# Two modulation blocks take their bias from transferred rows, added by VectorE, in place of one-hot products on TensorE

## The chip, the cores and the metric

The kernel runs on one core of a Trainium2 chip. The metric is the device time of one execution in microseconds (us), given as the median of several runs. The engines are named as in the profile: PE (TensorE, matrix products), DVE (VectorE), ACT (ScalarE), POOL (GpSimd) and SP (SyncE, here only a queue that issues transfers).

## The reference

One inference step of a two-layer network on 384 tokens (128 of context, 256 latent) of width 1024, all in float32. Each layer has two halves; both take a shift, a scale and a gate, for context and latent tokens apart, from a modulation:

```python
def modulation(cond, w_mod, b_mod):
    m = jax.nn.silu(cond) @ w_mod + b_mod
    return jnp.split(m[:, None, :], 6, axis=-1)
```

`cond` is one vector for the context and one for the latent tokens, so `m` is two rows of 6144 numbers. In the first half, `h = x * (1 + scale1) + shift1` is projected to the inputs of three groups of heads (neighbourhood attention, retention, differential attention), their outputs are concatenated, projected, gated and normalised. In the second half, `h = x * (1 + scale2) + shift2` goes through a mixture of 32 experts, two for each token, and is gated and normalised again.

## The kernel before, in words

The tokens lie in three tiles of 128 rows, the channels in eight chunks of 128. For each layer the program runs a *front* (projection, attention, retention), the output projection, a router, and then 16 pairs of experts. All weights stream from HBM through 13 places of 1 MB in a ring and eight more places that are borrowed from other buffers when these are free. SP issues the loads in a fixed order, and each waits until the place has been released by its last reader; so PE's progress sets when loads start.

The order of the front is one list, `FRONT`, written by `front_order()` (from line 231). Each engine walks through this same list and does its own part of each entry. An entry "job" is one product on PE into a PSUM bank and one drain of the bank by ACT or DVE, as a table says.

The 6144 columns of `m` are three blocks of 2048. Block 0 (shift1, scale1) is computed early, by `early_mods`. Blocks 1 and 2 (gate1, shift2 and scale2, gate2) are eight "mod" jobs each, one for each chunk of channels, and fill PE's time between the steps of retention: four ahead of "states", then two, two, three, three and two, with the scores and outputs of the three tiles between them. A mod job is four products (line 1050): each takes the two conditioning vectors (padded to 32 columns) against 512 columns of the weights, and writes its own 32 partitions of the bank. So row 32g+k of the bank holds columns 512g to 512g+511 of conditioning k; eight rows are of use.

The bias is added on PE (lines 1052 to 1060): beside one of the eight chunks, eight products with a one-hot column pick the rows of the bias out of a table `brow` and add them into the same bank. After the eighth job ACT copies the bank to SBUF, to `modrow_l` (line 1781). SP then stores the eight rows to HBM (`store_rows`, line 877) and reads them back to all partitions (`load_rows`, line 866); DVE needs them in the second half of the stage (line 2606). Block 2's load comes ahead of the first expert loads on SP's queue.

`modrow_l` lies where the attention heads keep their exponentials, so it is free only after the last head.

On DVE, the retention entries are: the states (lines 2096 to 2100), the decayed scores of a tile (2110), and its sum and normalisation (2119 or 2123 to 2128, then 2131 to 2136). On POOL: `power` and the rest of the normalisation (2729, 2815 to 2819). On PE: states 1152, scores 1169, outputs 1183 and 1191; then the output projection, line 1300 for the channels that need no transpose and 1308 for the others, with the transposes at line 1288 (`mix_T`). The transposes of tile 0 reuse the banks of the mod jobs and wait until ACT and DVE have done all drains of the front (lines 1282 and 1283). Line 1326 turns the router's input.

The names in the profile: `ps` is PSUM, `ring` and `arena` hold weights and most tiles, `small`, `tables` and `bias` hold constants and, later, weights.

Of the kernel before, what the change touches and what calls it, by code (L numbers as in the profile page):

```python
# [230 lines left out]
def front_order():  # L231
# [19 lines left out]

    def mod(b, ch):
        jobs.append(("mod", b, ch))
        drains.append("act" if ch == CH - 1 else None)
        banks.append(8 - b)
        order.append(("job", len(jobs) - 1))

# [207 lines left out]
def build(nc, x_prompt, x_sample, c, cache_na_k, cache_na_v, state_ret, cache_diff_k, cache_diff_v, c_ctx,  # L465
# [12 lines left out]
    with ExitStack() as ctx:  # L478
# [183 lines left out]
        small_in, bias_in = signal("small_in", 16 * N_SMALL), signal("bias_in", 32 + 64)  # L662
        rows_in = signal("rows_in", 16 * 8)
        late_ready, late_copied = signal("late_ready", 2), signal("late_copied", 2)
        diff_out, results_out = signal("diff_out", 32), signal("results_out", 16 * 4)
        h2_stored = signal("h2_stored", 16 * (TILES + 1))
        xr_in = [signal(f"xr_in{i}", 16 * len(range(2 - i, PAIRS, 2))) for i in range(2)]
# [9 lines left out]
        rope_done = signal("rope_done", 2)  # L677

        bias_masked = signal("bias_masked", 4)
        lg_a, lg_b, lg_c = signal("decay_abs", 1), signal("decay_soft", 2), signal("decay_log", 1)  # L680
        dec_exponent, tables_ready = signal("dec_exponent", 1), signal("tables_ready", 9)
        kdec_scaled = signal("kdec_scaled", 1)
        lam_dot = signal("lam_dot", 1)
        lam_exp, lam_ready = signal("lam_exp", 1), signal("lam_ready", 1)
# [351 lines left out]
        def _(pe):  # L1036
# [8 lines left out]
            def mod_slice(bank, l, b, ch, weights):  # L1045

                for g in range(4):
                    mm = pe.matmul(ps[32 * g:32 * g + 32, bank, 0:512], cond[:, ch, :], weights[:, 512 * g:512 * g + 512],  # L1050
                                   start=(ch == 0), stop=(ch == CH - 1))
                if ch == (BIAS_STEP if l == 0 and b == 0 else 0):
                    if l == 0 and b == 0:
                        pe.wait_ge(const_in.sem, 32)
                    for g in range(4):
                        for h in range(2):
                            r, n = ((l * MOD_BLOCKS + b) * 4 + g) * 2 + h, brow.shape[0]
                            mm = pe.matmul(ps[32 * g:32 * g + 32, bank, 256 * h:256 * h + 256],
                                           kc[0:n, K_ID + r:K_ID + r + 1].to_broadcast([n, 32]), brow[:, :],
                                           start=False, stop=False)  # L1060
                return mm
# [681 lines left out]
        def _(act):  # L1743
# [8 lines left out]
            def tables(l, part):  # L1752

                if part == 0:
                    act.wait_ge(lg_a.sem, lg_a.at(l, 1))
                    act.activation(lg[:, 1], lg[:, 0], ACT.Exp, scale=-1.0).then_inc(lg_b.sem, 1)
                    act.wait_ge(lg_b.sem, lg_b.at(l, 1))
                    act.activation(lg[:, 2], lg[:, 1], ACT.Ln, bias=ones[:, 0:1]).then_inc(lg_b.sem, 1)
                elif part == 1:
                    act.wait_ge(lg_c.sem, lg_c.at(l, 1))  # L1760
                    for a, (qc, kcol) in enumerate(((K_IP1, K_127J), (K_128I, K_J))):
                        act.activation(qdec[:, a, :], lg[:, 3, a, :], ACT.Exp, scale=kc[:, qc:qc + 1])\
                            .then_inc(tables_ready.sem, 1)
                        act.activation(kdec[:, a, :], lg[:, 3, a, :], ACT.Exp, scale=kc[:, kcol:kcol + 1])\
                            .then_inc(tables_ready.sem, 1)
                        for b in range(2):
                            hp = slice(64 * b, 64 * b + 64)
                            act.activation(cdec[hp, a, :], lg[hp, 3, a, b::2], ACT.Exp, scale=float(P))\
                                .then_inc(tables_ready.sem, 1)
                elif part == 2:  # L1770
                    act.wait_ge(dec_exponent.sem, dec_exponent.at(l, 1))
                    act.activation(decay[:, :, :], decay[:, :, :], ACT.Exp).then_inc(tables_ready.sem, 1)

            def drain_job(l, j):
                if DRAIN[j] != "act":
                    return
                kind, what, where = JOBS[j]
                act.wait_ge(job_ready.sem, job_ready.at(l, j + 1))
                bank = ps[:, BANK[j], :]
                if kind == "mod":  # L1780
                    act.activation(modrow_l[what - 1], bank, ACT.Copy).then_inc(job_act.sem, 1)
                elif kind == "xT":
                    if what == 0 and where == 0:
                        act.wait_ge(early_done.sem, early_done.at(l, 2))
                    k, cols = min(what, 1), slice(what * P, (what + 1) * P)
                    for i in range(4):
                        ch = 4 * where + i
                        ins = act.activation(hT[:, ch, cols], bank[:, i * P:(i + 1) * P], ACT.Identity,  # L1788
                                             bias=modc[:, 0, ch, k:k + 1], scale=modc[:, 1, ch, k:k + 1])
                    ins.then_inc(job_act.sem, 1)  # L1790
                else:
                    n, dst = drain_to(kind, what, where)
                    act.activation(dst, job_view(j, n, dst), ACT.Copy, scale=RET_SCALE if kind == "rkT" else 1.0)\  # L1793
                        .then_inc(job_act.sem, 1)
# [203 lines left out]
        def _(dve):  # L1998
# [7 lines left out]
            def drain_job(l, j):  # L2006
# [7 lines left out]
                if kind == "xT":  # L2014
                    k, cols = min(what, 1), slice(what * P, (what + 1) * P)
                    for i in range(4):
                        ch = 4 * where + i
                        ins = dve.tensor_scalar(hT[:, ch, cols], bank[:, i * P:(i + 1) * P],
                                                modc[:, 1, ch, k:k + 1], modc[:, 0, ch, k:k + 1], ALU.mult, ALU.add)
                    ins.then_inc(job_dve.sem, 1)  # L2020
                else:
                    n, dst = drain_to(kind, what, where)
                    dve.tensor_copy(dst, job_view(j, n, dst)).then_inc(job_dve.sem, 1)
# [10 lines left out]
            def tables(l, part, chain):  # L2034

                if part == 0:
                    chain.link(dve.tensor_scalar(lg[:, 0], dec[:, :, :], -1.0, None, ALU.mult))
                    dve.tensor_tensor(lg[:, 0], lg[:, 0], dec[:, :, :], ALU.max).then_inc(lg_a.sem, 1)
                elif part == 1:
                    dve.wait_ge(lg_b.sem, lg_b.at(l, 2))  # L2040
                    chain.link(dve.tensor_scalar(lg[:, 3], dec[:, :, :], 0.0, None, ALU.min))
                    dve.tensor_tensor(lg[:, 3], lg[:, 3], lg[:, 2], ALU.subtract).then_inc(lg_c.sem, 1)
                elif part == 2:
                    dve.wait_ge(lg_c.sem, lg_c.at(l, 1))
                    if l == 0:
                        dve.wait_ge(rows_zeroed.sem, 16 * ZERO_STEPS)
                    for h in range(RET_HEADS):
# [2 lines left out]
                    for h in range(RET_HEADS):  # L2050
                        ins = dve.scalar_tensor_tensor(decay[:, h, :], kc[:, K_B:K_B + P], lg[:, 3, 1, h:h + 1],
                                                       decay[:, h, :], ALU.mult, ALU.add)
                    ins.then_inc(dec_exponent.sem, 1)
                else:
                    dve.wait_ge(tables_ready.sem, tables_ready.at(l, 9))
                    dve.tensor_scalar(kdec[:, :, :], kdec[:, :, :], RET_SCALE, None, ALU.mult).then_inc(kdec_scaled.sem, 1)
# [635 lines left out]
        def _(pool):  # L2692
# [76 lines left out]
            for l in range(DEPTH):  # L2769
# [30 lines left out]
                wait_drained(pool, l, JOB_NO["nkc", 0, None], JOB_NO["pN", 6, 0], JOB_NO["pN", 7, 0])  # L2800
                store(new_na_k[0, one].rearrange("o p h d -> (o p) (h d)"), nkc, results_out)
                store(new_na_v[0, one].rearrange("o p h d -> (o p) (h d)"), pn[:, 0, C_NV:C_NV + NA_W], results_out)
                wait_alone(pool, state_done, state_done.at(l, 1))
                for b in range(2):
                    store(new_ret_state[0, one, :, b::2].rearrange("o a h k v -> k (o a) h v"),
# [84 lines left out]
```

## Time and profile before

| what | us |
|---|---|
| median of three runs | 1090.65 |
| lowest, highest | 1088.41, 1091.98 |
| span of the profiled execution | 1085.6 |
| median less that span | 5.05 |
| PE busy | 1033.9 (95% of the span) |
| DVE busy | 428.1 (39%) |
| ACT busy | 233.2 (21%) |
| POOL busy | 184.7 (17%) |

The profile gives the span from the first to the last instruction and no other time for that execution, so 5.05 is the difference between a median and one span. A busy PE is not PE at its peak, since products overlap. Each product of float32 shows as two PE rows. The two layers take about half of the span each; the retention stage of layer 0 lies at 227 to 260 us, that of layer 1 at 747 to 780.

### The profile page before, as it was taken

How to read it: one execution, taken by the hardware profiler on the slowest of the kernel's cores; microseconds unless marked ns; L12 is line 12 of the kernel's file. 1: busy time of each engine (PE TensorE's matmuls, PEld its weight loads, DVE VectorE, ACT ScalarE, POOL GpSimd, SP SyncE). 2: the span in 40 equal slices, each digit the busy share in tenths (PEclk: the TensorE clock that was granted, in tenths of full speed). 3: DMA queues.
4: the chain of work that ended last, by engine and by line, in shares of the span. 5: the costliest groups of instructions: out<-in, count | busy, mean ns of one | idle time of the engine just before them, and what ended most of it. 6: DMA issues, size and time to landing. Idle time of an engine off the chain costs nothing.

```text
span 1085.6 us, 16580 instructions
## 1 busy us (share of the span) xinstructions
PE 1033.9 (95%) x6604; PEld 685.8 (63%) x6605; DVE 428.1 (39%) x1034; ACT 233.2 (21%) x562; POOL 184.7 (17%) x190
## 2 busy tenths in 40 slices
PE   8999999999999999999989999999999999998885
PEld 2766877547866665555548577774787666655442
DVE  0034556225874221131164454542587622113117
ACT  0322325120021111111232332432001111111123
POOL 0122502005011111111111200200501111111112
PEclk9999999999989999999999999999999999999998
DMA  8995932698999999999989922226897999999984
GB/s 353 281 291 118 355 144 93 259 372 300 377 357 389 417 420 418 418 418 417 402 286 300 285 78 78 92 84 231 285 423 305 399 418 419 418 418 418 419 354 168
DMA packets 101682, 338.63 MB, mean 312 GB/s; under 512 B 20220, under 2 KB 61260, under 8 KB 69476
## 3 DMA queue, kind: packets, MB, share of 16 engines
q1 hardware_dynamic: 87456, 309.31, 74.0%
q0 software_dynamic: 13280, 25.08, 7.1%
q10 hardware_dynamic: 868, 3.15, 0.7%
q8 instruction: 54, 0.88, 0.3%
q14 instruction: 24, 0.20, 0.0%
HBM read 333.60 MB, written 28.25 MB: 333 GB/s over the span
## 4 chain that ended last, share of the span: by engine, by line
PE 76%; DMA 11%; SPq 7%; DVE 3%; ACT 1%; issue 1%; DVEq 0%; POOLq 0%; ACTq 0%
PE ps L1119 17%; PE ps L1446 14%; PE ps L1112 9%; SPq L959 7%; PE ps L1469 7%; PE ps L1308 5%; PE ps L1050 4%; PE ps L1300 3%; DMA tables<-in_exp_w_down 3%; DMA ring<-in_exp_w_up 3%; DMA arena<-in_exp_w_up 3%; PE ps L1415 2%; DMA ring<-in_w_mod 2%; PE ps L1407 2%; PE ps L1256 1%; PE ps L1232 1%
## 5 line engine op out<-in xcount | busy, mean ns | idle before, releaser
L1119 PE MATMUL ps<-ring,arena 128*128 128x256 f32 x864 | 194.0, 381 | 1.2 <-ACT arena L1788 1.2
L1446 PE MATMUL ps<-ring,arena 128*64 128x256 f32 x1264 | 182.0, 384 | 4.0 <-DMA ring<-in_exp_w_up 2.7
L1119 PEld LDWEIGHTS ps<-ring,arena 128*128 128x128 f32 x864 | 161.4, 190 | 25.3 <-issue 4.7
L1446 PEld LDWEIGHTS ps<-ring,arena 128*64 128x64 f32 x1264 | 111.8, 138 | 51.6 <-issue 7.8
L1112 PE MATMUL ps<-arena,ring 128*128 128x384 f32 x288 | 96.9, 490 | 0.2 <-ACT arena L1793 0.2
L1446 PE MATMUL ps<-arena 128*64 128x256 f32 x528 | 91.1, 381 | 0.1
L1469 PE MATMUL ps<-ring,arena 128*64 128x512 f32 x304 | 79.9, 596 | 4.5 <-DMA ring<-in_exp_w_down 3.6
L2430 DVE TENSOR_TENSOR arena<-arena,ps 128x256 f32<-128x256 f32 x32 | 13.5, 421 | 174.5 <-ACT arena L1863 174.5
L2736 POOL DMA_INDIRECT arena<-token_rows,arena x30 | 30.9, 1029 | 284.6 <-PE ps L1415 215.0
L1112 PEld LDWEIGHTS ps<-arena,ring 128*128 128x128 f32 x288 | 53.3, 190 | 36.1 <-issue 1.8
L2421 DVE COPY arena<-ps 128x512 f32<-128x512 f32 x32 | 22.1, 692 | 117.6 <-PE ps L1415 117.6
L1446 PEld LDWEIGHTS ps<-arena 128*64 128x64 f32 x528 | 54.5, 137 | 16.4 <-issue 1.2
L1793 ACT ACTIVATE arena<-ps 128x256 f32<-128x256 f32 (+1 forms) x62 | 25.9, 425 | 150.5 <-PE ps L1119 94.5
L1863 ACT ACTIVATE arena<-ps 128x256 f32<-128x256 f32 x32 | 12.3, 384 | 203.8 <-PE ps L1446 203.8
L1308 PE MATMUL ps<-ring,arena 128*128 128x256 f32 x240 | 53.9, 380 | 0.0
L1469 PEld LDWEIGHTS ps<-ring,arena 128*64 128x64 f32 x304 | 24.2, 137 | 41.0 <-issue 38.5
L1050 PE MATMUL ps<-ring,cond 128*32 128x512 f32 x368 | 45.2, 599 | 4.5 <-DMA ring<-in_w_mod 3.3
L1308 PEld LDWEIGHTS ps<-ring,arena 128*128 128x128 f32 x240 | 45.1, 190 | 5.9
L1469 PE MATMUL ps<-arena 128*64 128x512 f32 x104 | 45.3, 614 | 3.2 <-DMA bias<-in_exp_w_down 2.2
L1415 PEld LDWEIGHTS ps<-kc,arena 128*128 128x128 f32 x256 | 31.1, 195 | 24.5 <-issue 23.1
L1852 ACT ACTIVATE arena<-ps 128x512 f32<-128x512 f32 x32 | 19.1, 597 | 118.1 <-PE ps L1415 118.0
L2741 POOL DMA_INDIRECT expert_rows<-arena x30 | 31.3, 1042 | 72.0 <-DVE arena L2437 46.0
(327 smaller groups left out, 1473.6 us busy)
## 6 DMA issues: line engine op xcount, KB each, us to landing
ring<-in_w_mod SPq DMA_DIRECT2D x46, 1024.0 KB, 7.7
ring<-in_exp_w_gate SPq DMA_DIRECT2D x44, 1024.0 KB, 23.0
ring<-in_exp_w_down SPq DMA_DIRECT2D x39, 1024.0 KB, 23.0
ring<-in_exp_w_up SPq DMA_DIRECT2D x37, 1024.0 KB, 20.9
ring<-in_w_in SPq DMA_DIRECT2D x24, 1024.0 KB, 11.9
arena<-in_exp_w_up SPq DMA_DIRECT2D x19, 1024.0 KB, 23.0
arena<-in_exp_w_gate SPq DMA_DIRECT2D x14, 1024.0 KB, 20.7
arena<-in_exp_w_down SPq DMA_DIRECT2D x13, 1024.0 KB, 28.6
```

What stands on the lines that cost most here:

```text
L959: sp.dma_start(dst, src).then_inc(ring_full[place].sem, 16)
L1050: mm = pe.matmul(ps[32 * g:32 * g + 32, bank, 0:512], cond[:, ch, :], weights[:, 512 * g:512 * g + 512], start=(ch == 0), stop=(ch == CH - 1))
L1112: mm = pe.matmul(out[:, 0:TOKENS], w[:, ch, :], hT[:, ch, :], start=(ch == 0), stop=(ch == CH - 1))
L1119: mm = pe.matmul(out[:, 0:w], hT[:, ch, where * P:(where + 1) * P], unit(l, name)[:, ch, 0:w], start=(ch == 0), stop=(ch == CH - 1))
L1300: pe.matmul(ps[:, 2 * t + u // 2, (u % 2) * UCOL:(u % 2 + 1) * UCOL], mixed(ch, t), unit(l, name)[:, ch, :], start=(ch == 0 and u % 2 == 0 ...
L1308: mm = pe.matmul(ps[:, 2 * t + u // 2, (u % 2) * UCOL:(u % 2 + 1) * UCOL], mixed(ch, t), unit(l, ("wout", u))[:, ch, :], start=False, stop ...
L1415: mm = pe.transpose(ps[:, bank, k * P:(k + 1) * P], src[:, 4 * b + k::CH], ident)
L1446: mm = pe.matmul(ps[64 * w:64 * w + 64, i % 2, kind * FF:(kind + 1) * FF], xgT[:, ch, w * SLOTS:(w + 1) * SLOTS], weights[:, ch * FF:(ch + ...
L1469: mm = pe.matmul(ps[64 * w:64 * w + 64, 5 + n, :], hidT[i % 2][:, j, 64 * w:64 * w + 64], weights[:, j * D + n * 512:j * D + (n + 1) * 512 ...
L1793: act.activation(dst, job_view(j, n, dst), ACT.Copy, scale=RET_SCALE if kind == "rkT" else 1.0)\
L2736: pool.indirect_dma_start(xr[i % 2], None, h2d, bass.IndirectOffsetOnAxis(ap=idxu[:, 2 * i + 1:2 * i + 2], axis=0), bounds_check=TOKENS, o ...
L2741: pool.indirect_dma_start(rows, bass.IndirectOffsetOnAxis(ap=idxu[:, 2 * i:2 * i + 1], axis=0), result_rows(i), None, bounds_check=ROWS - ...
```

## The change

Blocks 1 and 2 no longer get their bias on PE. POOL issues four transfers for each layer (two blocks, two conditionings) that lay the bias from HBM into the eight useful rows of `modrow_l`, once the last head's values are computed. The bank is drained by DVE, not ACT, with an add of what lies in `modrow_l`. Block 0 keeps its one-hot products. Three signals of another step are merged into one, with the same order of counts; one of the three pairs of lines is shown.

```diff
     def mod(b, ch):
         jobs.append(("mod", b, ch))
-        drains.append("act" if ch == CH - 1 else None)
+        drains.append("dve" if ch == CH - 1 else None)
...
+        mod_bias_in = signal("mod_bias_in", 16 * 2 * (MOD_BLOCKS - 1))
...
-        lg_a, lg_b, lg_c = signal("decay_abs", 1), signal("decay_soft", 2), signal("decay_log", 1)
-        dec_exponent, tables_ready = signal("dec_exponent", 1), signal("tables_ready", 9)
+        decay_input, lg_b = signal("decay_input", 3), signal("decay_soft", 2)
+        tables_ready = signal("tables_ready", 9)
...
-                if ch == (BIAS_STEP if l == 0 and b == 0 else 0):
-                    if l == 0 and b == 0:
+                if b == 0 and ch == (BIAS_STEP if l == 0 else 0):
+                    if l == 0:
                         pe.wait_ge(const_in.sem, 32)
...
-                    act.wait_ge(lg_a.sem, lg_a.at(l, 1))
+                    act.wait_ge(decay_input.sem, decay_input.at(l, 1))
...
-                if kind == "mod":
-                    act.activation(modrow_l[what - 1], bank, ACT.Copy).then_inc(job_act.sem, 1)
-                elif kind == "xT":
+                if kind == "xT":
...
+                elif kind == "mod":
+                    dve.wait_ge(mod_bias_in.sem, mod_bias_in.at(l, mod_bias_in.step))
+                    dve.tensor_tensor(modrow_l[what - 1], bank, modrow_l[what - 1], ALU.add).then_inc(job_dve.sem, 1)
...
+                wait_alone(pool, head_ready, head_ready.at(l, N_ATT))
+                for b in range(1, MOD_BLOCKS):
+                    for k in range(2):
+                        pool.dma_start(modrow_l[b - 1][k::32, :],
+                                       b_mod[l, b * MOD_W:(b + 1) * MOD_W].rearrange("(g n) -> g n", g=4))\
+                            .then_inc(mod_bias_in.sem, 16)
                 wait_alone(pool, state_done, state_done.at(l, 1))
```

The places where this moves instructions are on DVE and POOL. On DVE, at the end of the retention stage of layer 0, the rows before are these (a name in brackets is a signal that the row waits for: `dve_link` is the step before on DVE itself, `rows_in` the rows that SP loads back):

```order
L2131 TENSOR_REDUCE norm_s<-arena 128x6 [waits ret_done]
L2132 TENSOR_SCALAR norm_s<-norm_s 128x6 [waits dve_link]
L2133 TENSOR_TENSOR arena<-arena,norm_s 128x384 [waits dve_link]
L2134 TENSOR_TENSOR arena<-arena 128x384 [waits dve_link]
L2135 TENSOR_REDUCE norm_s<-arena 128x6 [waits dve_link]
L2136 TENSOR_SCALAR norm_s<-norm_s 128x6 [waits dve_link]
L2606 SCALAR_TENSOR_TENSOR arena<-ring 128x1024 [waits rows_in]
```

and in the changed kernel, where the lines have other numbers, these:

```order
L2133 TENSOR_REDUCE norm_s<-arena 128x6 [waits ret_done]
L2134 TENSOR_SCALAR norm_s<-norm_s 128x6 [waits dve_link]
L2135 TENSOR_TENSOR arena<-arena,norm_s 128x384 [waits dve_link]
L2136 TENSOR_TENSOR arena<-arena 128x384 [waits dve_link]
L2137 TENSOR_REDUCE norm_s<-arena 128x6 [waits dve_link]
L2138 TENSOR_SCALAR norm_s<-norm_s 128x6 [waits dve_link]
L2022 TENSOR_TENSOR arena<-ps,arena 128x512 [waits mod_bias_in,job_ready]
L2608 SCALAR_TENSOR_TENSOR arena<-ring 128x1024 [waits rows_in]
```

The drain of block 2 (L2022) is a new row behind the normalisation of the last tile. The drain of block 1, the same instruction, stands earlier, between the decayed scores of tile 0 and those of tile 1:

```order
L2112 TENSOR_TENSOR arena<-ps,tables 128x3x128 [waits sct_ready,state_done]
L2112 TENSOR_TENSOR arena<-ps,tables 128x3x128
L2022 TENSOR_TENSOR arena<-ps,arena 128x512 [waits mod_bias_in,job_ready]
L2112 TENSOR_TENSOR arena<-ps,tables 128x3x128 [waits sct_ready]
L2121 COPY arena<-ps 128x384 [waits ret_ready]
```

Before, the rows of the two tiles followed each other there. On POOL the same stretch in the changed kernel, from the stores of the new keys and values to the first step of the normalisation:

```order
L2727 DMA out_2<-arena 128x384 [waits job_dve,job_act]
L2727 DMA out_3<-arena 128x384
L2808 DMA arena<-in_b_mod 4x512 [waits head_ready]
L2808 DMA arena<-in_b_mod 4x512 x3
L2727 DMA out_4<-arena 64x6x64 [waits state_done]
L2731 TENSOR_TENSOR norm_s<-norm_s,kc 128x6 [waits ret_var]
```

The four rows of L2808 are new, with a wait of their own ahead; the others stood in this order before.

## Rows read from the trace of the kernel before

**Rows 1.** The chain that ended last, share of the span by engine.

```profile
PE 76%; DMA 11%; SPq 7%; DVE 3%; ACT 1%; issue 1%; DVEq 0%; POOLq 0%; ACTq 0%
```

**Rows 2.** Timeline of PE, layer 0: start, us, engine, line, operation, [idle before].

```profile
211.07 0.44 PE L1256 MATMUL ps<-arena 128*64 128x128 f32 x4
...
242.06 1.09 PE L1058 MATMUL ps<-brow,kc 48*32 48x256 f32 x16
243.07 1.92 PE L1050 MATMUL ps<-ring,cond 128*32 128x512 f32 x16
...
258.99 0.71 PE L1288 MATMUL ps<-kc,arena 128*128 128x128 f32 x5
...
285.67 1.04 PE L1326 MATMUL ps<-kc,arena 128*128 128x128 f32 x8
```

**Rows 3.** Timeline of DVE, layer 0, retention to the router's input.

```profile
237.04 1.02 DVE L2110 TENSOR_TENSOR arena<-ps,tables 128x384 f32<-128x384 f32 x2 [1.18 <-PE ps L1169]
239.70 1.02 DVE L2110 TENSOR_TENSOR arena<-ps,tables 128x384 f32<-128x384 f32 x2 [1.63 <-PE ps L1169]
...
250.07 0.56 DVE L2127 TENSOR_TENSOR arena<-arena 128x384 f32<-128x384 f32 x1
...
255.75 0.97 DVE L2127 TENSOR_TENSOR arena<-arena 128x384 f32<-128x384 f32 x1
...
261.17 0.17 DVE L2136 TENSOR_SCALAR norm_s<-norm_s 128x6 f32<-128x6 f32 x1
268.17 1.22 DVE L2606 SCALAR_TENSOR_TENSOR arena<-ring 128x1024 f32<-128x1024 f32 x1 [6.83 <-DMA ring<-mod_rows]
...
281.68 1.29 DVE L2269 SCALAR_TENSOR_TENSOR arena<-arena,ln_s,ring 128x1024 f32<-128x1024 f32 x1 [0.53 <-POOL ln_s L2729]
...
285.87 0.69 DVE L2278 TENSOR_TENSOR arena<-ps,bias 128x512 f32<-128x512 f32 x1 [0.39 <-PE ps L1308]
```

**Rows 4.** Timeline of ACT, layer 0: the two drains.

```profile
238.85 0.60 ACT L1781 ACTIVATE arena<-ps 128x512 f32<-128x512 f32 x1 [8.38 <-PE ps L1050]
256.43 0.60 ACT L1781 ACTIVATE arena<-ps 128x512 f32<-128x512 f32 x1 [16.99 <-PE ps L1050]
```

**Rows 5.** Timeline of POOL, layer 0.

```profile
236.48 1.37 POOL L2725 DMA_DIRECT2D out<-arena  x2 [64.43 <-DVE arena L2100]
...
249.07 1.01 POOL L2819 TENSOR_TENSOR arena<-arena 128x384 f32<-128x384 f32 x1
```

**Rows 6.** Transfers at 230 to 300 us: issues, KB each, median us to landing.

```profile
out<-arena POOLq DMA_DIRECT2D x2, 96.0 KB, 5.8
```

**Rows 7.** Timeline of SP's queue, layer 0.

```profile
257.06 1.03 SPq L877 DMA_DIRECT2D mod_rows<-arena  x2
259.90 1.75 SPq L866 DMA_DIRECT2D ring<-mod_rows  x4
...
300.41 0.33 SPq L959 DMA_DIRECT2D ring<-in_exp_w_gate  x1
```

**Rows 8.** Stretches: length, busy us (rows) by engine, PE clock, transfer share, GB/s.

```profile
295.00:300.00 5.00, 5.00 (x26) 4.41 (x26) 3.63 (x6) 0.00 (x0) 1.39 (x1) 1.00 0.14 61
510.00:520.00 10.00, 10.00 (x76) 5.60 (x74) 1.71 (x3) 1.75 (x4) 1.00 (x1) 1.00 1.02 417
```

**Rows 9.** Timeline of PE and of DVE, layer 1: transposes, last norm row.

```profile
778.96 0.71 PE L1288 MATMUL ps<-kc,arena 128*128 128x128 f32 x5
...
781.14 0.17 DVE L2136 TENSOR_SCALAR norm_s<-norm_s 128x6 f32<-128x6 f32 x1
```

**Rows 10.** Timeline of PE late in layer 1: two of its stops.

```profile
1003.53 3.65 PE L1469 MATMUL ps<-ring,arena 128*64 128x512 f32 x16 [2.30 <-DMA ring<-in_exp_w_down]
...
1035.05 0.61 PE L1469 MATMUL ps<-small,arena 128*64 128x512 f32 x1 [2.07 <-DMA arena<-in_exp_w_down]
```

**Rows 11.** Stretches behind these two stops, columns as in rows 8.

```profile
1003.50:1008.50 5.00, 4.97 (x28) 2.65 (x29) 0.19 (x1) 0.64 (x2) 0.00 (x0) 1.00 1.02 421
...
1035.00:1040.00 5.00, 4.95 (x16) 1.79 (x16) 0.00 (x0) 0.00 (x0) 0.00 (x0) 0.66 1.01 419
```

More of the change, by code:

```diff
@@ L1759, in tables @@
                 elif part == 1:
-                    act.wait_ge(lg_c.sem, lg_c.at(l, 1))
+                    act.wait_ge(decay_input.sem, decay_input.at(l, 2))
                     for a, (qc, kcol) in enumerate(((K_IP1, K_127J), (K_128I, K_J))):
@@ L1770, in tables @@
                 elif part == 2:
-                    act.wait_ge(dec_exponent.sem, dec_exponent.at(l, 1))
+                    act.wait_ge(decay_input.sem, decay_input.at(l, 3))
                     act.activation(decay[:, :, :], decay[:, :, :], ACT.Exp).then_inc(tables_ready.sem, 1)
@@ L2037, in tables @@
                     chain.link(dve.tensor_scalar(lg[:, 0], dec[:, :, :], -1.0, None, ALU.mult))
-                    dve.tensor_tensor(lg[:, 0], lg[:, 0], dec[:, :, :], ALU.max).then_inc(lg_a.sem, 1)
+                    dve.tensor_tensor(lg[:, 0], lg[:, 0], dec[:, :, :], ALU.max).then_inc(decay_input.sem, 1)
                 elif part == 1:
@@ L2041, in tables @@
                     chain.link(dve.tensor_scalar(lg[:, 3], dec[:, :, :], 0.0, None, ALU.min))
-                    dve.tensor_tensor(lg[:, 3], lg[:, 3], lg[:, 2], ALU.subtract).then_inc(lg_c.sem, 1)
+                    dve.tensor_tensor(lg[:, 3], lg[:, 3], lg[:, 2], ALU.subtract).then_inc(decay_input.sem, 1)
                 elif part == 2:
-                    dve.wait_ge(lg_c.sem, lg_c.at(l, 1))
+                    dve.wait_ge(decay_input.sem, decay_input.at(l, 2))
                     if l == 0:
@@ L2052, in tables @@
                                                        decay[:, h, :], ALU.mult, ALU.add)
-                    ins.then_inc(dec_exponent.sem, 1)
+                    ins.then_inc(decay_input.sem, 1)
                 else:
```

## The prediction

> **What bounds the kernel now.** I read first the chain of work that ended last [rows 1]: 76% of the span is TensorE (PE), 11% waits for transfers, 3% VectorE (DVE). Then the PE timeline of the retention stage of layer 0, where two of the four removed groups lie [rows 2]: from the mod products to the router turn PE rows follow each other without an idle mark, so here a microsecond taken from PE, or added ahead of it, is a microsecond of the end, if what comes later lets it through. Then DVE and ScalarE (ACT) in the same stretch [rows 3, 4], POOL and the transfer queue [rows 5 to 7], and the transfer share by stretch [rows 8], to see whether a shift of PE there reaches the end.
>
> It does. The end of a layer is set by transfers: their share is 1.02 at 510 to 520 us. But they are not one unbroken stream from the retention stage on. At 295 to 300 us the share is 0.14 [rows 8], and the load that ends this gap is issued at 300.41 [rows 7], when PE has used a part of the output weights. So the full stream of expert weights starts at PE's time; when PE is later, the stream is later and so is the layer's end. I pass shifts of PE at 260 us on in full.
>
> **The change part by part.**
>
> *Removed from PE.* One group of eight one-hot products (16 rows, two for each product) starts at 242.06 and the next row at 243.07: 1.01 us [rows 2]. There are four such groups, two in each layer, all on PE's unbroken path: 2.02 us for each layer, 4.04 in all. Whatever DVE does for PE here starts from PE's own products, so it moves along. One group lies ahead of the retention states, one behind the output of tile 0: what lies between moves by 1.01, what follows by 2.02.
>
> *First drain moved to DVE (block 1).* ACT drained it at 238.85 [rows 4]; in the new kernel the bank is ready 1.01 earlier, at 237.84. DVE has then finished the decayed scores of tile 0 (237.04 + 1.02 - 1.01 = 237.05, rows 3). The add is new; the nearest row is a DVE tensor_tensor of 128x512 with one operand in PSUM and one in SBUF, 0.69 us (285.87, rows 3), so it ends at 238.53. The next DVE row, the scores of tile 1, moves from 239.70 to 238.69. The add fits before it: cost 0, with 0.16 us of cover. Bounds of the add: 0.56 us (128x384, at 250.07) and 1.22 (128x1024, at 268.17); with the upper one DVE is 0.4 us late here, with the lower one 0. I take the row of the same width.
>
> *Second drain moved to DVE (block 2).* This is the term that decides. ACT was free and drained this bank at 256.43 to 257.03 [rows 4]. DVE is not free: by the order of the new kernel the add stands behind the whole normalisation of tile 2, whose last row is at 261.17 and lasts 0.17 [rows 3]. All of that moves 2.02 earlier: 261.34 - 2.02 = 259.32. The add then takes 0.69 (0.56 to 1.22) and about 0.1 for its start and the signal: 260.1. PE's transposes of tile 0 (L1288, at 258.99, rows 2) wait for every drain of both engines. Their own predecessors would be done at 258.99 - 2.02 = 256.97. So PE saves 2.02 us and then stands still for 3.1: net 1.1 us later. Layer 1 is alike: 781.14 + 0.17 - 2.02 + 0.8 = 780.1 against 778.96, 1.1 later [rows 9]. For both layers: +2.2.
>
> *POOL beside DVE.* POOL's rows for tile 0 follow the part that moves by 1.01, DVE's addition for tile 1 the part that moves by 2.02. POOL's last row of tile 0, at 249.07, comes to 248.06 to 249.07; DVE's addition of two SBUF operands (0.56 us alone) comes to just there. Next to a POOL row the same instruction took 0.97 at 255.75 [rows 3, 5]. The delay is 0 if DVE starts first, 0.4 as in that row, or 0.9 if it waits out the whole POOL row; DVE's chain to the second drain carries it. I take 0.4 for each layer: +0.8.
>
> *Clock.* What I price separately is what a stop of 3.1 us does to PE's clock. PE waited 2.30 us before 1003.53 [rows 10] and kept the full clock behind it [rows 11]; it waited 2.07 us before 1035.05, and the granted clock was 0.66 over 1035 to 1040 [rows 11], that is, half rate (1.2 in place of 2.4 GHz) for (1 - 0.66) / 0.5 x 5 = 3.4 us, which costs 1.7 us of work. So a stop of two microseconds may or may not bring a fall; at 3.1 us, longer than both, I give each layer 0.6. Ends: 0 and 1.7 for each layer. The matmuls behind the stop are dense and on the path, nothing covers them. I take one fall in the two layers, less a little that lies inside the stop: +1.6. The Trainium skill, "TensorE: Matmul & The Clock Gate", Part 1, says that the throttled rate is the default and activity releases it; by that rule a stop of this length would cost a fall in both layers, and the sum below would be 6.3 in place of 4.6. The trace agrees only in part: one of the two stops brought a fall.
>
> *Added transfers.* Eight transfers of 8 KB (four for each layer) on POOL's queue, behind the last attention head. POOL waits there for DVE 64.43 us anyway [rows 5], and issuing two stores takes it 1.37 us, so four take 2.7, well inside. A POOL transfer of this stretch lands in a median of 5.8 us [rows 6]. The last head's values on PE (211.07, rows 2) end before 212 us, and the first add is due at 237.84: 25 us for 2.7 + 5.8, hidden, cost 0. From a landing of 23 us on it would show (a rival below). Behind them on POOL is only the store of the states, which waits longer.
>
> *What is queued behind the later drain.* The transfer queue waits for it: mod rows to memory at 257.06, back as rows at 259.90 [rows 7], read by DVE at 268.17 [rows 3]. All this comes 3.1 us later at most. DVE's rows end in the first router input at 281.68 + 1.29 = 282.97, at most 286.1 in the new kernel; PE comes for it at 285.67 + 1.5 (the two terms above) = 287.2 [rows 2, 3]. Cover 1.1 us: cost 0; if half of the lateness were added elsewhere, 0.5. The first expert loads also start 3.1 later, but they end in the gap at 295 to 300 [rows 8]. ACT gains two times 0.60 us for which nobody waits. The signals that were merged keep their counts' order: 0.
>
> *Sum.* -4.04 removed, +6.2 of stops (two of 3.1), +0.8, +1.6: 1085.6 becomes 1090.2 us of span. The profiled execution shows a span only; the median of the runs, 1090.65, is 5.05 above it, which I leave as it is: 1090.65 + 4.6 = 1095.2.
>
> **The rivals.**
> 1. *The stops are absorbed* (no change, 1090.65; at most +1). Mechanism: the expert stream sets the end, and the DVE steps after 300 us, not PE, release its last early load. For: share 1.02 at 510 to 520. Against: the gap at 295 to 300 shows that the stream waits for PE.
> 2. *The wait is hidden and the kernel is faster.* Mechanism: PE's transposes do not find the second drain late, since DVE reaches it early; then only the removal is left, 4.04 us: 1086.6. It decides if DVE's rows after its second reduction shrink by 3.1 us. For: ACT's drain today ends 2 us before its use. Against: the add's place in the order behind L2136, and a chain that waits for its own last step.
> 3. *The transfers land late.* Mechanism: the 2 KB rows queue behind 1 MB loads on the same 16 engines, and DVE stands at the first add, with the scores of tile 1 behind it, for which PE waits. From 23 us on it decides; at 30 us it costs 7 us for each layer, about 1109. Against: 5.8 us in rows 6.
> 4. *A fall in both layers*: 1096.9; *in none*: 1093.6.
>
> **How the numbers follow.** The stop reaches the end: 0.82 (one fall 0.40 at 1095.2, two 0.28 at 1096.9, none 0.14 at 1093.6). Absorbed 0.10, faster 0.05, late transfers 0.03. What this kernel's measurement can tell from no change is 0.3%, 3.3 us: 1087.4 to 1093.9. Slower: 0.33 + 0.24 of the first two, 0.02 of the third, 0.03 of the late transfers: 0.62. Same: 0.11 + 0.12 of these cases and 0.09 of the absorbed one: 0.32. Faster: 0.05 + 0.01: 0.06. The range reaches down into the absorbed case and up to two falls with the upper POOL bound: 1089.5 to 1098.0; if the stop is passed on, 1092.5 to 1098.0.
>
> **What would show it.** In the new profile: no L1058 row after the early blocks; PE idle of about 3 us ahead of the tile-0 transposes, put down to a DVE row of the new add, in both layers; the add at 0.69 us, starting right behind the last norm row; half-rate slices near 260 or 780; the load at 300.41 later by what PE lost. I am wrong if that idle is under 2 us, if the add stands elsewhere, or if PE is late at 300 us and the layer's end is not.

## The result, and the profile after

The changed kernel takes 1094.7 us (median of five runs, 1093.79 to 1095.86) against 1090.65 of the kernel before, in five runs of its own: a ratio of 1.004, 95% interval 1.0025 to 1.0055. The forecast was 1095.2. The time is near; of the terms that make it up, three had the wrong size, and their errors cancel (below).

Of the profiled execution this time both numbers are known: 1094.15 us, of which 1092.3 are span. The own time of the other executions lies as much above their span (a median of 1.84 to 1.87 us for each kernel). So the 5.05 us that the table above shows between the median before and one span were not all overhead: that execution, by the same 1.86, would have taken about 1087.5 us (an estimate), 3.2 less than the median. The two spans are 6.7 us apart, the two medians 4.05.

From the page of the changed kernel, engine shares (busy, share, instructions) and the chain that ended last, against [rows 1]:

```profile
PE 1034.0 (95%) x6540; PEld 686.2 (63%) x6541; DVE 431.4 (39%) x1038; ACT 231.0 (21%) x558; POOL 189.8 (17%) x198
PE 76%; DMA 11%; DVE 5%; SPq 5%; ACT 2%; issue 1%; DVEq 0%; POOLq 0%; ACTq 0%
```

PE has 64 rows fewer and is busy just as long (1033.9 before). Where work was taken away and the busy time stays, what remains got slower, which points to the clock. In the chain DVE went from 3% to 5%.

Timeline of PE, layer 0 (start, us, engine, line, operation, [idle before and its releaser]), against [rows 2]:

```profile
240.55 2.78 PE L1051 MATMUL ps<-ring,cond 128*32 128x512 f32 x24
...
254.63 2.86 PE L1301 MATMUL ps<-ring,arena 128*128 128x256 f32 x12
260.40 1.30 PE L1289 MATMUL ps<-kc,arena 128*128 128x128 f32 x5 [2.91 <-DVE arena L2022]
261.49 5.20 PE L1301 MATMUL ps<-ring,arena 128*128 128x256 f32 x12
266.52 4.48 PE L1309 MATMUL ps<-ring,arena 128*128 128x256 f32 x20
...
290.07 1.04 PE L1327 MATMUL ps<-kc,arena 128*128 128x128 f32 x8
```

The one-hot rows are gone: 24 product rows run without a break from 240.55, where before eight, then the group, then sixteen stood. Ahead of the transposes of tile 0 PE is idle for 2.91 us, put down to line 2022, the new add. Behind the stop the same twelve rows of line 1301 that take 2.76 us in the undisturbed kernel take 5.20: half clock. I call a stretch at half rate a fall of the clock. The router turn stands at 290.07, before at 285.67.

Timeline of DVE, layer 0, against [rows 3]:

```profile
238.34 0.69 DVE L2022 TENSOR_TENSOR arena<-ps,arena 128x512 f32<-128x512 f32 x1 [0.78 <-PE ps L1051]
239.19 1.02 DVE L2112 TENSOR_TENSOR arena<-ps,tables 128x384 f32<-128x384 f32 x2 [0.16 <-PE ps L1170]
...
248.40 0.56 DVE L2129 TENSOR_TENSOR arena<-arena 128x384 f32<-128x384 f32 x1
...
259.48 0.17 DVE L2138 TENSOR_SCALAR norm_s<-norm_s 128x6 f32<-128x6 f32 x1
259.56 0.69 DVE L2022 TENSOR_TENSOR arena<-ps,arena 128x512 f32<-128x512 f32 x1
271.25 1.23 DVE L2608 SCALAR_TENSOR_TENSOR arena<-ring 128x1024 f32<-128x1024 f32 x1 [11.00 <-DMA ring<-mod_rows]
...
284.76 1.28 DVE L2271 SCALAR_TENSOR_TENSOR arena<-arena,ln_s,ring 128x1024 f32<-128x1024 f32 x1 [0.53 <-POOL ln_s L2731]
```

The first add waits for PE's product, takes 0.69 us, and DVE then still waits 0.16 for the next scores: the cover that the prediction gave it. The second add stands right behind the last norm row, at 259.56. The last row is the router's first input: done at 286.04, while PE comes for it at 290.07.

Timeline of PE, layer 1, against [rows 9]: the same stop.

```profile
783.87 0.74 PE L1289 MATMUL ps<-kc,arena 128*128 128x128 f32 x5 [2.92 <-DVE arena L2022]
784.45 4.44 PE L1301 MATMUL ps<-ring,arena 128*128 128x256 f32 x12
```

Stretches of five and ten microseconds (columns as in [rows 8]: length, busy time of PE, PEld, DVE, ACT and POOL, PE clock, transfer share, GB/s):

```profile
260.00:265.00 5.00, 4.60 (x14) 3.91 (x15) 0.25 (x1) 0.81 (x2) 4.69 (x5) 0.50 0.30 94
265.00:270.00 5.00, 5.00 (x22) 4.29 (x21) 0.00 (x0) 0.00 (x0) 0.20 (x1) 0.86 0.89 347
785.00:790.00 5.00, 5.00 (x17) 4.06 (x16) 0.00 (x0) 0.19 (x1) 3.42 (x4) 0.66 0.47 179
...
300.00:305.00 5.00, 5.00 (x24) 4.41 (x24) 3.99 (x7) 0.00 (x0) 1.53 (x1) 1.00 0.01 3
510.00:520.00 10.00, 10.00 (x76) 5.57 (x72) 1.52 (x3) 1.75 (x4) 0.00 (x0) 1.00 1.02 417
```

The sixth number after the length is the granted clock: 0.50, half rate, right behind the first stop, and 0.66 behind the second. In slices of one microsecond, layer 0 has 6.8 us at half rate (259.8 to 266.6), layer 1 has 3.4 (785.6 to 789). The gap in the transfers, at 295 to 300 us before [rows 8], has moved to 300 to 305. SP's queue shows the load that ends it, at 300.41 before [rows 7]:

```profile
304.80 0.33 SPq L960 DMA_DIRECT2D ring<-in_exp_w_gate  x1
```

It is 4.39 us later, as the router turn is (4.40): the stream of expert weights starts as much later as PE is.

Timeline of POOL, layer 0, against [rows 5], and its transfers (KB each, median us to landing), against [rows 6]:

```profile
212.80 2.28 POOL L2808 DMA_DIRECT2D arena<-in_b_mod  x4 [40.10 <-PE ps L1257]
235.99 1.40 POOL L2727 DMA_DIRECT2D out<-arena  x2 [20.91 <-DVE arena L2102]
...
248.56 1.27 POOL L2827 TENSOR_TENSOR arena<-arena 128x384 f32<-128x384 f32 x1
...
arena<-in_b_mod POOLq DMA_DIRECT2D x4, 8.0 KB, 5.4
```

Four issues in 2.28 us, landed in a median of 5.4, needed at 238.34: hidden, and POOL waits 20.91 us for DVE behind them.

### The profile page after: what moved, and what is told of

It is laid out like the page before. It is cut to its first block, busy times and chain, and to the rows that moved or that the text cites. A ratio compares the mean times of both kernels' runs of the same rounds, so it can differ in the third digit from the quotient of the medians.

```text
span 1092.3 us, 16466 instructions
## 1 busy us (share of the span) xinstructions
PE 1034.0 (95%) x6540; PEld 686.2 (63%) x6541; DVE 431.4 (39%) x1038; ACT 231.0 (21%) x558; POOL 189.8 (17%) x198
## 4 chain that ended last, share of the span: by engine, by line
PE 76%; DMA 11%; DVE 5%; SPq 5%; ACT 2%; issue 1%; DVEq 0%; POOLq 0%; ACTq 0%
PE ps L1120 17%; PE ps L1447 15%; PE ps L1113 8%; PE ps L1470 7%; DMA arena<-in_exp_w_up 5%; SPq L960 5%; PE ps L1309 5%; PE ps L1051 3%; PE ps L1301 3%; DMA ring<-in_exp_w_up 3%; PE ps L1416 2%; DMA ring<-in_w_mod 2%; PE ps L1408 2%; PE ps L1257 1%; PE ps L1233 1%
```

## A ruler for the comparison

Executions differ by a few microseconds between themselves, so I compare what is constant in them. PE is busy nearly without a break from the first value product of a head (line 1256 before, 1257 after) to the transposes of tile 0 (1288, 1289), and from there to the router turn (1326, 1327). The two lengths, in us from the start of the one row to the start of the other, were:

| kernel | to the transposes, layer 0, 1 | to the router turn, layer 0, 1 |
|---|---|---|
| before | 101.71, 92.62 | 26.68, 26.68 |
| changed | 102.47, 93.39 | 29.67, 28.40 |
| removal alone | 99.39, 90.31 | 27.47, 26.68 |
| DVE copies alone | 104.79, 95.69 | 26.71, 26.71 |
| DVE copies, again | 104.80, 95.68 | 28.39, 28.40 |
| stop filled | 102.49, 93.40 | 26.71, 26.70 |
| stop filled in part | 102.48, 93.39 | 26.71, 28.39 |
| block 1 alone | 100.55, 91.47 | 26.68, 26.68 |
| changed, again | 102.48, 93.40 | 28.39, 28.30 |
| early add | 99.40, 90.30 | 27.40, 26.69 |
| early add, again | 99.40, 90.30 | 26.69, 26.68 |
| rows late | 101.71, 92.61 | 27.53, 28.28 |

The first column repeats to 0.02 us from one execution to the next. So a difference of 0.1 us in it can be read, while the 95% intervals of the ratios below reach 1.7 to 2.7 us to each side. The second column is 26.7 unless the clock falls (1.6 to 3.0 more) or the rows for the router come late (0.7 to 1.6 more).

## The experiments

The theory: the removal is a gain; DVE's second drain, queued behind the normalisation of tile 2, is a stop of PE that costs more; the clock falls behind the stop. The rivals: the removal is worth nothing (the end is set elsewhere); the transfers or POOL cost; the path of the rows through memory carries the lateness; the falls have nothing to do with the stop. The experiments ran in three sessions, each on another chip and beside the kernel before: 1091.39 us there (24 runs), 1089.35 (23 runs) and 1091.62 (18 runs). Where a ratio is turned into microseconds, it is by the kernel before of the same session.

**The removal alone.** The changed kernel, both drains back on ACT, no transfers and no bias in blocks 1 and 2.

```diff
-        drains.append("dve" if ch == CH - 1 else None)
+        drains.append("act" if ch == CH - 1 else None)
...
+                if kind == "mod":
+                    act.activation(modrow_l[what - 1], bank, ACT.Copy).then_inc(job_act.sem, 1)
...
-                wait_alone(pool, head_ready, head_ready.at(l, N_ATT))
-                for b in range(1, MOD_BLOCKS):
-                    for k in range(2):
-                        pool.dma_start(modrow_l[b - 1][k::32, :],
...
```

> Left out: the bias of blocks 1 and 2 altogether; ACT drains both banks with its copy as before, and there are no transfers on POOL. This is the removal alone. If the removed one-hot products lay on the path that sets the end (1.16 us for each group of eight by the new trace, four groups), the time is 1090.65 - 4.6 = about 1086.0. If the expert stream sets the end whatever PE does at 260 us, it is 1090.6.

Measured: 1088.19 us, ratio 0.9969 (0.995 to 0.9989): 3.4 us faster by the ratio, 1.2 to 5.5 by its interval. The ruler says 2.32 us in layer 0 and 2.31 in layer 1. So each group is worth 1.16 us, not 1.01. Of these 4.6 us, 0.8 come back in layer 0, at the router turn:

```profile
258.36 0.71 PE L1289 MATMUL ps<-kc,arena 128*128 128x128 f32 x5
...
285.83 1.09 PE L1327 MATMUL ps<-kc,arena 128*128 128x128 f32 x8 [0.62 <-DVE arena L2270]
```

No stop at the transposes; at the router turn PE now waits 0.62 us for the input that DVE makes from the rows. The cover there is thin as soon as PE is early.

**The DVE drains alone.** The kernel before, one-hot products kept, both drains as copies by DVE.

```diff
-        drains.append("act" if ch == CH - 1 else None)
+        drains.append("dve" if ch == CH - 1 else None)
...
+                elif kind == "mod":
+                    dve.tensor_copy(modrow_l[what - 1], bank).then_inc(job_dve.sem, 1)
```

> The kernel before, with its one-hot products, but both banks are drained by a DVE copy in the places where the changed kernel adds. This is the move of the drains alone. If the wait for the second drain is what costs, PE stops about 3.1 us in each layer with nothing saved: +6.2, and +1.6 to +4.7 for stretches at half clock: 1098.5 to 1101.5. If the move of the drains costs nothing and the transfers or POOL do, 1090.6.

Measured: 1100.61 us, ratio 1.0085 (1.0062 to 1.0109).

```profile
265.09 0.74 PE L1288 MATMUL ps<-kc,arena 128*128 128x128 f32 x5 [2.92 <-DVE arena L2022]
265.67 2.76 PE L1300 MATMUL ps<-ring,arena 128*128 128x256 f32 x12
```

The stop is there without any transfer, any bias row and any removal; the ruler gives +3.08 and +3.07. And the parts add up: -2.32 + 3.08 = +0.76, which is what the changed kernel has (+0.76, +0.77). So nothing is left for the transfers, for the wait on them or for POOL in this stretch. But here the clock did not fall behind either stop: the second row takes its full-rate 2.76 us. Yet the time is 3.1 us above what the ruler gives (6.15). The mean granted clock of its five runs is 0.9858 against 0.9885; the difference times 1090 us makes 2.9 us, an estimate. So the other executions may have had falls that the profiled one has not; the later runs bear on this.

**The stop filled.** The changed kernel with three products of 128x512 for each layer, which nobody reads, ahead of the transposes.

```diff
                 out_local(l, 0, (0, 1))
+                fill(3, 3, 512)
                 mix_T(l, 0)
```

> The changed kernel, and three products of 128x512 that nobody reads (about 2.7 us) on PE ahead of the transposes of tile 0, in the stop. The wait stays, the idle time goes. If the half-clock stretches behind the stop are a cost of their own, they vanish and the time is 1090.65 - 4.6 + 5.8 + 0.2 = about 1092. If the stop itself is all, it stays at 1094.7.

Measured: 1092.6 us, ratio 1.0009 (0.9994 to 1.0025).

```profile
259.95 2.74 PE L1375 MATMUL ps<-kc 128*128 128x512 f32 x6
263.04 0.74 PE L1289 MATMUL ps<-kc,arena 128*128 128x128 f32 x5 [0.35 <-DVE arena L2023]
263.62 2.76 PE L1301 MATMUL ps<-ring,arena 128*128 128x256 f32 x12
```

PE is no earlier by the ruler (102.49, 93.40), but the clock stays up behind both (mean 0.9898 against 0.9885 before), and the ratio is 1.0009 where the changed kernel has 1.004 and, in another session below, 1.0059. The interval of the first touches this one at 1.0025, that of the second lies clear above it. Useless work in a stop that is there anyway was a gain here, so the fall is a cost of its own; how large, these ratios tell only roughly (3.4 and 5.5 us, both across sessions).

**The add moved forward.** The changed kernel, with block 2's add inside DVE's step for tile 2, behind its sum and ahead of its normalisation.

```diff
+                if t == 2:
+                    drain_job(l, JOB_NO["mod", MOD_BLOCKS - 1, CH - 1])
                 dve.wait_ge(ret_done.sem, ret_done.at(l, t + 1))
...
-                        drain_job(l, i)
+                        if i != JOB_NO["mod", MOD_BLOCKS - 1, CH - 1]:
+                            drain_job(l, i)
```

> The changed kernel, but DVE adds and drains block 2 within its step for tile 2, right behind the sum and ahead of the normalisation. If the place of the second drain is the cause, there is no stop and no fall, and the removal is left: 1086.0, faster than both. If the move to DVE or the transfers cost otherwise, it stays above 1090.

Measured: 1084.56 us, ratio 0.9941 (0.992 to 0.9962). Both rows, of DVE and of PE:

```profile
254.73 0.68 DVE L2022 TENSOR_TENSOR arena<-ps,arena 128x512 f32<-128x512 f32 x1
...
256.50 0.71 PE L1289 MATMUL ps<-kc,arena 128*128 128x128 f32 x5
```

The add is done at 255.41, PE comes at 256.50 and does not wait. This version is faster than both kernels. Once more, in the third session:

> Once more the changed kernel with block 2's add inside VectorE's step for tile 2, behind its sum. By PE's rows: 2.3 us earlier in each layer, less 0.7 at the router turn of layer 0, so 3.9 us under the kernel before, ratio 0.9964; what the first run had beyond that (ratio 0.9941, clock 0.9909 against 0.9885) would be a clock with fewer falls, for which I have no cause, so I expect 0.993 to 0.997.

Measured: 1085.17 us, ratio 0.9943 (0.9921 to 0.9965). PE's rows account for 3.9 us in the first, where the router turn of layer 0 waits, and for 4.6 in the second, where it does not. The ratios give 6.4 and 6.2, with intervals that reach down to 4.1 and 3.8, so the surplus is hardly clear of the noise. The mean granted clock was 0.9909 and 0.9927, against 0.9885 and 0.9882 of the kernel before, which had no stop here either. Why its clock is higher stays open.

**Block 1 alone.** The changed kernel in block 1, its bias by transfers and DVE's add; block 2 as before. The edits against the changed kernel:

```diff
-        drains.append("dve" if ch == CH - 1 else None)
+        drains.append(("dve" if b == 1 else "act") if ch == CH - 1 else None)
...
-                if b == 0 and ch == (BIAS_STEP if l == 0 else 0):
-                    if l == 0:
+                if b != 1 and ch == (BIAS_STEP if l == 0 and b == 0 else 0):
+                    if l == 0 and b == 0:
...
-                for b in range(1, MOD_BLOCKS):
+                for b in range(1, 2):
```

> The changed kernel in block 1 alone: its bias by transfers and DVE's add, its group of one-hot products gone; block 2 as in the kernel before (one-hot products, ScalarE drains). My theory: the first add is free and the removal is worth 1.16 us for each group, so PE's transposes of tile 0 come 1.16 us earlier behind the start of the stage than in the kernel before, in both layers (100.55 and 91.46 us behind the first row of the stage, before 101.71 and 92.62), with no idle time ahead of them, and the time falls by about 2.3 us, a ratio near 0.998. Rival, that the transfers or the wait for them cost something where the rows do not show it: no gain, ratio 1.000 or above.

Measured: 1089.14 us, ratio 0.9988 (0.9971 to 1.0004). By time alone this decides nothing, as both expectations lie in the interval. The ruler does: 100.55 and 91.47, 1.16 and 1.15 us earlier than before, with the whole of block 1's change in it (transfers, wait, add). The first add is free.

**The changed kernel again.**

> The changed kernel once more, on the chip of the others, for more executions of it. The stops are in every execution, net 0.77 us for each layer. If each stop brings a fall of TensorE's clock in most executions, as in the two layers of the first profile: mean granted clock over the executions about 0.003 under that of the kernel before, half-rate slices right behind both stops (near 260 and 784 us) again, and the time 4 to 5 us above the kernel before. If the two falls of the first profile were falls that would have come anyway at another place: the same mean clock as before to 0.001, no half-rate slice at one or both stops, and 1.5 to 2.5 us above.

Measured: 1096.46 us, ratio 1.0059 (1.0044 to 1.0075), mean clock 0.9847 (6 runs) against 0.9893 of the kernel before (23 runs).

```profile
261.56 1.07 PE L1289 MATMUL ps<-kc,arena 128*128 128x128 f32 x5 [2.92 <-DVE arena L2022]
262.43 4.14 PE L1301 MATMUL ps<-ring,arena 128*128 128x256 f32 x12
...
784.22 1.30 PE L1289 MATMUL ps<-kc,arena 128*128 128x128 f32 x5 [2.93 <-DVE arena L2022]
785.31 3.83 PE L1301 MATMUL ps<-ring,arena 128*128 128x256 f32 x12
```

A fall behind both stops again, 3.4 us of half rate each.

**The rows late.** The kernel before; the store of block 2's row waits for DVE's last normalisation row.

```diff
                 wait_drained(sp, l, JOB_NO["mod", b, CH - 1])
+                if b == MOD_BLOCKS - 1:
+                    wait_alone(sp, ret_var, ret_var.at(l, TILES))
```

> The kernel before, in which only the store of block 2's row to memory waits for DVE's last normalisation row of tile 2 (261.3 in place of 257.06 us), so that the rows come back some 4.3 us later, with no stop of PE and no removal. By my step on the rows path: DVE's first router input has 2.7 us of cover before PE asks for it in the kernel before, so PE is idle at the router turn for 4.3 - 2.7 = 1.6 us in layer 0 and no more in layer 1, and the time rises by 1.6 to 3.2 us, ratio about 1.002. Rival, that the path of the rows (or the expert loads queued behind it) and not PE's stop carries the lateness of the changed kernel to the end: 4.3 us in each layer, 8.6 in all, ratio 1.008.

Measured: 1093.08 us, ratio 1.004 (1.0023 to 1.0057).

```profile
286.86 1.09 PE L1328 MATMUL ps<-kc,arena 128*128 128x128 f32 x8 [0.68 <-DVE arena L2271]
...
807.78 1.09 PE L1328 MATMUL ps<-kc,arena 128*128 128x128 f32 x8 [1.44 <-DVE arena L2271]
```

The ruler has +0.85 in layer 0 and +1.60 in layer 1: 2.45 in all, where I had expected 1.6 in layer 0 and nothing in layer 1. By DVE's first row behind the transfers, counted from the first value product as in the ruler, the rows came 3.5 us later in layer 0 and 4.9 in layer 1, against 2.7 and 3.35 us of cover in the kernel before; I had taken 4.3 us and layer 0's cover. The medians are 3.7 us apart, 1.3 more than the rows explain, which stand at the lower edge of the interval; the mean clock is no lower (0.9906 against 0.9893), and the rest stays open. The rival's 8.6 us is out. In the changed kernel PE is late itself and waits for nothing at this turn.

**The stop shortened, and the copies again.** The first is the changed kernel with one product in the stop in place of three; the second repeats the DVE copies.

```diff
                 out_local(l, 0, (0, 1))
+                fill(3, 1, 512)
                 mix_T(l, 0)
```

> The changed kernel with one product more for each layer, which nobody reads, in the stop of PE ahead of the tile-0 transposes (0.9 us of the 2.9; three filled it in the earlier run). PE's rows behind the stop stay where they are: 102.5 and 93.4 us behind the first row of the stage, with about 2.0 us of idle time. If any stop of some two microseconds in this place brings the fall of the clock: half-rate slices behind both stops, mean granted clock about 0.003 to 0.005 under that of the kernel before, 4 to 6 us above it. If the fall needs the longer stop: no half-rate slice there, the clock of the kernel before to 0.001, and 1.5 to 2.5 us above.

Measured: 1094.38 us, ratio 1.0034 (1.0014 to 1.0054), mean clock 0.9872 against 0.9882.

```profile
260.19 0.74 PE L1289 MATMUL ps<-kc,arena 128*128 128x128 f32 x5 [2.07 <-DVE arena L2023]
260.77 2.75 PE L1301 MATMUL ps<-ring,arena 128*128 128x256 f32 x12
...
781.49 1.22 PE L1289 MATMUL ps<-kc,arena 128*128 128x128 f32 x5 [2.07 <-DVE arena L2023]
782.51 3.99 PE L1301 MATMUL ps<-ring,arena 128*128 128x256 f32 x12
```

> Once more the kernel before with both drains as copies by VectorE and the one-hot products kept, whose two stops of 2.9 us had no half-rate slice behind them in the first profile. If a stop of 2.9 us brings a fall in most executions: half-rate slices behind at least one of the two stops now, mean granted clock 0.003 to 0.005 under that of the kernel before, ratio 1.008 to 1.010. If what PE does ahead of the stop (the one-hot products, in the changed kernel gone) decides: no half-rate slice behind either stop again, the clock within 0.002 of that before, ratio about 1.006.

Measured: 1099.93 us, ratio 1.0065 (1.0041 to 1.009), mean clock 0.9863 against 0.9882.

```profile
265.84 4.44 PE L1300 MATMUL ps<-ring,arena 128*128 128x256 f32 x12
...
791.46 4.44 PE L1300 MATMUL ps<-ring,arena 128*128 128x256 f32 x12
```

The same stop of 2.07 us brought no fall in one layer and a fall in the other, in one execution. The copies, which had none, now have two, with the same instructions. So neither what PE does ahead of the stop nor a length between 2.07 and 2.92 decides alone: a stop of this size is a chance of a fall. Over the profiled executions:

| idle time ahead of the transposes | layers seen | with a fall right behind |
|---|---|---|
| 2.9 us (changed twice, copies twice) | 8 | 6 |
| 2.07 us (filled in part) | 2 | 1 |
| 0.35 us (filled) | 2 | 0 |
| none (before, removal, block 1, early add twice, rows late) | 12 | 0 |

PE's other stops in the same twelve profiles bear this out. Nearly all stand ahead of the expert products (line 1469 of the kernel before), where PE waits for weights: of 23 stops of 2.4 to 3.1 us, 15 had a fall right behind them, and of 16 stops of 2.0 to 2.4 us, six.

## Why the prediction came out, step by step

*The bound.* Right, as far as the runs tell it apart from the clock. The shifts of PE reach the end: the router turn is 4.40 us later in the profiled pair, the load that ends the transfer gap moved with it, and the share at 510 to 520 is 1.02 as before. The pair's 6.7 us of span can be followed: 0.65 ahead of the stage, +0.76 net of the stop, +2.99 of clock make 4.40; then 0.89 comes back up to layer 1's first input product (600.38 against 596.87), 0.63 is added before its first head's values, then +0.77 and +1.72 to 6.63 at the router turn of layer 1. In the kernel before, two falls lay behind the router turn of layer 0 (at 312 and 322 us, 3.4 us each at half rate) and none in the changed one; what else moved in these stretches I did not separate.

*The removal.* Too small: 1.16 us for each group in place of 1.01, 4.64 in place of 4.04. The prediction took the start of the group and of the next row. What the group does to the rows beside it is part of its price. The scores that follow, before and changed:

```profile
244.93 0.94 PE L1169 MATMUL ps<-arena 64*128 64x128 f32 x12
...
243.26 0.94 PE L1170 MATMUL ps<-arena 64*128 64x128 f32 x12
```

From the first of the 24 product rows to the scores it is 3.87 us before (from 241.06) and 2.71 changed (from 240.55): 1.16. Of the 0.15 beyond the group's own 1.01, 0.10 lies in the eight rows ahead of it (1.00 us from start to start, a third of 2.71 without the group) and 0.05 in the sixteen behind.

*The first drain.* Right: 0.69 us, cover 0.16, cost 0, confirmed by block 1 alone.

*The second drain.* Right in place, cause and size: 3.08 us on the ruler against 3.1. The idle mark is 0.17 shorter, 2.91, as it counts from the end of the row ahead, and without a stop the next row starts 0.17 before that end (2.86 us long at 256.30 in the kernel before, the next at 258.99).

*POOL beside DVE.* Wrong: 0 in place of 0.8. In both layers DVE's addition started first (248.40, POOL's row at 248.56) and kept its 0.56 us, and POOL's row took 1.27 in place of the 1.01 of [rows 5]. I had named this case (0 if DVE starts first) and then taken the value of the row where POOL was first. The GPSIMD page of the Trainium skill ("GPSIMD Engine Reference", 1. Specifications) says that POOL's access to SBUF contends with DVE instructions with two SBUF inputs. The trace agrees, and in these rows the one that starts second pays.

*The clock.* The mechanism was right, the term too small: 1.6 in place of 2.9. The prediction's chance of 0.6 for each layer is near the 6 of 8 seen, but the sum then took one fall, where two such chances make 1.2 and the runs 1.5. The price of a fall was 1.6 to 1.7 us in five of the six, as taken from [rows 11]; one was double (6.8 us of half rate, 2.99 us). Over the eight stops of 2.9 us the second stretch of the ruler is longer by 1.44 in the mean, 2.9 for two layers. In the first profile of the changed kernel both layers had one, at 2.99 and 1.72 us. The prediction had read the Trainium skill's rule ("TensorE: Matmul & The Clock Gate", Part 1), that the throttled rate is the default and activity releases it, as a fall in both layers, 6.3 us in all. That reading is too strong: the trace has 6 falls behind 8 such stops, and none in either layer of one execution. The changed kernel itself had 4 of 4, at 4.05 us above the kernel before in the first measurement and 6.4 in the second session.

*Transfers, the rows.* 0 as forecast in the changed kernel, with 4.0 us of cover at the router turn (286.04 against 290.07); 2.99 of it is the double fall, so 1.0 would be left without one, near the 1.1 forecast. The cover is there only because PE is late: with PE early (removal alone, early add) the rows cost 0.7 to 0.8 us in layer 0 in two of three executions.

*The sum.* With the measured terms: -4.64 + 6.16 + 0 + 2.9 = +4.4, against +4.6 forecast and +4.05 measured. The second session has +6.4 by its ratio, 2 more than the sum. Its mean clock is 0.0046 under that of the kernel before, 5.0 us of 1090 by the estimate used for the copies, where the sum has 2.9: the falls behind the two stops are not all of it, and where the rest comes from stays open. (The estimate is rough: for the early add again it gives 4.9 us, where 1.6 are left to explain.) So the agreement of 4.6 with 4.05 is luck in two ways: errors of -0.6, -0.8 and +1.3 nearly cancel, and the first measurement came out lower than the second. The place of the largest cost, and that it is larger than the gain, came from the order on DVE; this part was no luck: the run of the early add, which changes only that place, shows it.

## What to carry to other kernels

When work moves from an idle engine to a busy one, price the wait by what is queued ahead of it there, not by its own duration: the add costs 0.69 us, its place in DVE's order 3.1. Look for an earlier place in the same order before giving up the change; here six rows further up turned a loss of 0.4% into a gain of 0.6%. Beside a stop of TensorE count a chance of a clock fall behind it, at its price in rows of the same trace, and where a stop can't be avoided, filling it with products that nobody reads can be worth it; here it took the loss from 0.4% and 0.6% to 0.1%.

## What was not expected of the hardware

The clock's falls are in part a matter of the execution: the same instructions with the same stop of 2.92 us had no fall in one execution and two in the next. Nor do they need a stop of this size: in 16 of the 24 layers of the twelve profiled executions PE goes to half rate 25 to 28 us behind the router turn, where its longest idle time nearby is 0.69 us. Apart from the end of the program, most falls last 3.4 us, some 6.8. Most recur at a few places of the program (this one, the transposes behind a stop, the waits for expert weights); which of these places fall changes from one execution to the next. Single executions of the kernel before differ by up to 9.6 us (1088.54 to 1098.15 in one session), and the falls are part of it. PE's own rows between two of its marks repeat to 0.02 us meanwhile, where no fall and no wait lies between them. Comparing such marks, and the granted clock apart from them, tells a change of 1 us that the medians cannot.
